# An HGRN2 and RWKV-7 layer on eight cores: norms by full-matrix means, the sample's decays by a repeating transfer, its states cast by transfers

### Which function is being tuned?

```python
def _hgrn2_branch(u_a, lb, hgrn_norm_w, s0):
    ...
    o, S = _gla_chunked(q, k, i, logf, s0)          # S: (B, 4 heads, 128, 128)
    o = o * rsqrt(mean(square(o), axis=-1, keepdims=True) + HGRN_NORM_EPS)   # over 128
    o = o * hgrn_norm_w.reshape(4, 128)
    return o.reshape(B, T, 512) * silu(g), S

def _rwkv7_branch(...):
    ...
    def step(S, xs):                                 # S: (B, 8 heads, 64 value, 64 key)
        rt, wt, kt, vt, kkt, at = xs
        sk = einsum('bhij,bhj->bhi', S, kkt)
        S = S * wt[:, :, None, :] - sk[..., None] * (kkt * at)[:, :, None, :] + vt[..., None] * kt[:, :, None, :]
        return S, einsum('bhij,bhj->bhi', S, rt)
    S, y = lax.scan(step, s0, ...)
    mean = y.mean(-1, keepdims=True)                 # over 64
    var = mean(square(y - mean), axis=-1, keepdims=True)
    yn = (y - mean) * rsqrt(var + GN_EPS)
    ...
```

### Which lines change?

- **Norms.** The mean matrices are 128x128 now, so the sums of squares come out repeated on all 128 rows. Each tile or quarter has its own mean matmul, its own Ln and its own Exp over 128 rows, written over the squares in SBUF. The spreading matmuls are gone and VectorE reads the factor from SBUF. For the keys' norms the spread stays.
- **Decays of the sample.** The selection matrix and the 64x64 matmuls are gone. The decays are written to DRAM (`gd`) and read back per pair of heads, each row repeated over 64 partitions, into one buffer of 128x1024; the transfer for the next pair waits for the product before it. VectorE multiplies a pair's states in one operation.
- **HGRN states of the sample.** Four float buffers instead of two; the bf16 copies are made by casting transfers from DRAM in GpSimd's queue, into two buffers.
- **Order.** All the lists of counts that weave the streams are set anew (SAMPLE_STEPS, DENSE_PARTS, CHAIN_STEPS), and the PSUM banks of the means.

```diff
+    cf[:, F_MEAN64:F_MEAN64 + 128] = same / 64.0
+    cf[:, F_MEAN128:F_MEAN128 + 128] = 1.0 / 128
     for jj in range(4):
-        cf[:, F_MEANT + 8 * jj + 2 * jj:F_MEANT + 8 * jj + 2 * jj + 2] = 1.0 / 128
         for half in range(2):
             cf[2 * jj + half, F_SPREAD8 + 128 * jj + 64 * half:F_SPREAD8 + 128 * jj + 64 * half + 64] = 1.0
-    return c, cf, cs, esel.reshape(64, 1024)
+    return c, cf, cs
...
-
-PROMPT_BANKS = Banks((0, 1), (2, 3), (2, 3), 4, 4, (2, 3), (4, 0), (2, 0), (3, 0), (4, 0), (2, 3), 4, (2, 3), 2)
-SAMPLE_BANKS = Banks((5, 6), (7, 7), (6, 7), 6, 6, (7, 7), (7, 192), (7, 0), (7, 64), (7, 128), (6, 6), 7, (6, 6), 1)
+Banks = collections.namedtuple("Banks", "x kt su att ms n2 pd pa rn bs var gate lag")
+
+PROMPT_BANKS = Banks((0, 1), (2, 3), (2, 3), 4, (4, 2, 3, 4), (4, 0), (2, 0), (3, 0), (4, 0), (2, 3), (0, 1), (2, 3), 2)
+SAMPLE_BANKS = Banks((5, 6), (7, 7), (6, 7), 6, (6,), (7, 192), (7, 0), (7, 64), (7, 128), (6, 6), (7, 7), (6, 6), 1)
...
-SAMPLE_STEPS = ("000040000041001300000100000110100200", "000102110010000110100000100001010000", "010000001011012002013000200002020020", "010001002000220022011103000001010110", "0110201102024101210100")
+SAMPLE_STEPS = ("010020001001000104000000000100200010", "100100000202000110200010000001100101", "002100020001011100020102101012201000", "100001010101040001100020100110000000", "2001011202101030221044")
 DENSE_PARTS = {
...
 }
 CHAIN_STEPS = (
...
 )
...
             A = Arena(ary, YA, 8192)
             B.att = [v4(A.bf(512))]
-            B.rs8, B.sq = A.f32(256), [A.f32(256)]
+            B.sq = [A.f32(256)]
             B.Ei, B.kf = two(A.f32, n), two(A.f32, n)
             A = Arena(ary, 3072)
-            B.s0b, B.vbd, B.csts = v16(A.bf(2048)), v16(A.bf(2048)), A.bf(2048)
-            B.s0f = [v16(YR[0]), v16(YR[1])]
+            s0b, B.vbd, B.csts = v16(A.bf(2048)), v16(A.bf(2048)), A.bf(2048)
+            B.s0b = [s0b, v16(Arena(ary, 4096, 3072).bf(2048))]
+            B.s0f = [v16(YR[0]), v16(YR[1]), v16(ary[:, 4096:6144]), v16(ary[:, 6144:8192])]
             return B
...
-            B.ysq, B.yn, B.t2 = two(A.f32, n), four(A.f32, n), four(A.f32, n)
-            B.rstd8 = A.f32(n)
+            B.ysq, B.yn, B.t2 = four(A.f32, n), four(A.f32, n), four(A.f32, n)
 
         def rwkv_buffers(n):
...
                 sp_keep_x(e, p)
-            for j in range(4):
-                e.wait_ge(*on("hst_dve.s0", j))
-                e.dma_start(out=hg_s[:, j, :, :].rearrange("b k v -> k b v"), in_=HB[SAMPLE].s0f[j % 2]).then_inc(*land(f"o_hgs{j % 2}", *([j] if j < 2 else [])))
-                if j < 2:
-                    sp_hgrn_state_in(e, j + 2)
             for p in (4, 5):
                 name, *key = x_done(0, p)
                 e.wait_ge(*on(name, *key))
                 e.wait_ge(*on(f"kept{p}"))
+                sp_hgrn_state_in(e, p - 2)
+            for j in range(4):
+                e.wait_ge(*on("hst_dve.s0", j))
+                e.dma_start(out=hg_s[:, j, :, :].rearrange("b k v -> k b v"), in_=HB[SAMPLE].s0f[j]).then_inc(*land(f"o_hgs{j}"))
+            for j in (2, 3):
+                e.wait_ge(*on(f"o_hgs{j}"))
             for q in range(4):
                 e.dma_start(out=RB[SAMPLE].s0n[q], in_=swk[:, 2 * q:2 * q + 2, :, :].rearrange("b h i k -> (h i) b k")).then_inc(*land(f"s0n{q}"))
             after_hgrn(e, GR[SAMPLE])
-            e.dma_start(out=RB[SAMPLE].esel[0:64, :], in_=esel_d).then_inc(*land("esel"))
             for p in (2, 3):
                 sp_keep_y(e, p)
+            e.wait_ge(*on("states_act.G_tm"))
+            e.dma_start(out=gd.rearrange("h b k -> b h k"), in_=heads(RB[SAMPLE].G_tm[3:64:4, :])).then_inc(*land("gd"))
+            e.wait_ge(*on("gd"))
+            sp_decay_in(e, 0)
             for q in range(4):
-                e.wait_ge(*on("states_dve.wk", q, 1))
+                e.wait_ge(*on("states_dve.wk", q))
+                if q < 3:
+                    sp_decay_in(e, q + 1)
                 e.dma_start(out=wk_s[:, 2 * q:2 * q + 2, :, :].rearrange("b h i k -> (h i) b k"), in_=RB[SAMPLE].s0n[q]).then_inc(*land(f"o_wks{q}"))
...
 
+        def sp_decay_in(e, q):
+            for par, hs in enumerate((lo64, hi64)):
+                src = gd[2 * q + par:2 * q + par + 1, :, :].rearrange("h b k -> h (b k)").to_broadcast([64, 1024])
+                e.dma_start(out=RB[SAMPLE].decay[hs, :], in_=src).then_inc(*land("decay_in", q, par))
+
...
                     e.dma_start(out=HB[SAMPLE].csts, in_=csts_d).then_inc(*land("csts_h"))
+                    e.wait_ge(*on("g_mm", 0, 3))
+                    e.wait_ge(*on("g_mm", SAMPLE, 3))
+                    e.wait_ge(*on("kept2"))
+                    for j in range(4):
+                        if j >= 2:
+                            e.wait_ge(*on("hst_pe.so", j - 2))
+                        e.dma_start(out=HB[SAMPLE].s0b[j % 2], in_=shg[:, j, :, :].rearrange("b k v -> k b v")).then_inc(*land(f"s0b{j % 2}", j))
                     pool_y_cast(e, 2)
                     pool_y_cast(e, 3)
...
                 e.wait_ge(*on("sq", b, i))
-                m = e.matmul(pst[K.ms][0:8, 0:4 * r], cstf[:, F_MEANT + 8 * i:F_MEANT + 8 * i + 8], B.sq[i][:, 0:4 * r], start=i == 0, stop=i == len(T) - 1)
-            m.then_inc(*inc("ms_mm", b))
-            yield
-            e.wait_ge(*on("rs8", b))
-            if not g.is_s:
-                e.wait_ge(*on("hs_dve.St", 8 * b + 7))
-            for i in T:
-                if i >= 2:
-                    e.wait_ge(*on("ho_dve.x", b, i - 2))
-                e.matmul(pst[K.rb[i % 2]][:, 0:4 * r], spread8(i), B.rs8[0:8, 0:4 * r], start=True, stop=True).then_inc(*inc("rb_mm", b, i))
-                yield
+                if i == 1:
+                    e.wait_ge(*on("hs_dve.St", 8 * b + 7))
+                if i == 3:
+                    e.wait_ge(*on("rs_ln", b, 0))
+                e.matmul(pst[K.ms[i]][:, 0:4 * r], mean128, B.sq[i][:, 0:4 * r], start=True, stop=True).then_inc(*inc("ms_mm", b, i))
+                yield
+            yield
 
 
...
             else:
                 e.wait_ge(*on("chain_dve.H", 8 * b + 7))
             for q in range(4):
                 if q >= K.lag:
-                    e.wait_ge(*on("yc", b, q - K.lag))
+                    e.wait_ge(*(on("yc", b, q - 1) if g.is_s else on("yrs_ln", b, q - 2)))
                     e.wait_ge(*on("post.t2", b, q - K.lag))
                 e.matmul(pst[yc[q % 2]][:, 0:n], cen64, B.y_sb[:, q, 0:n], start=True, stop=True).then_inc(*inc("post_pe.yc", b, q))
                 e.matmul(pst[K.bs[q % 2]][:, 0:n], cst[:, C_ONESBLK:C_ONESBLK + 128], B.pT[:, q, 0:n], start=True, stop=True).then_inc(*inc("post_pe.bs", b, q))
                 yield
-                e.matmul(pst[K.var][0:8, 0:n], cstf[:, F_MEAN8 + 8 * q:F_MEAN8 + 8 * q + 8], B.ysq[q % 2][:, 0:n], start=q == 0, stop=q == 3)._wait_ge(*on("ysq", b, q)).then_inc(*inc("post_pe.var", b, q))
-                yield
-            e.wait_ge(*on("rstd8", b))
-            e.wait_ge(*on("yc", b, 3))
+                e.wait_ge(*on("yc", b, q))
+                if q and g.is_s:
+                    e.wait_ge(*on("yrs_ln", b, q - 1))
+                e.matmul(pst[K.var[q % 2]][:, 0:n], mean64, B.ysq[q][:, 0:n], start=True, stop=True).then_inc(*inc("post_pe.var", b, q))
+                yield
             e.wait_ge(*on("post.t2", b, 3))
             for q in range(4):
                 if q >= K.lag:
                     e.wait_ge(*on("oTb", b, q - K.lag))
-                e.matmul(pst[yc[q % 2]][:, 0:n], spread8(q), B.rstd8[0:8, 0:n], start=True, stop=True).then_inc(*inc("post_pe.rs", b, q))
                 e.matmul(pst[K.gate[q % 2]][:, 0:n], wgu[:, q * 128:(q + 1) * 128], B.sgd[:, 0:n], start=True, stop=True).then_inc(*inc("post_pe.g", b, q))
...
             m.then_inc(*inc("states_pe.y"))
-            e.wait_ge(*on("esel"))
-            esel = B.esel[0:64, :].rearrange("p (b i) -> p b i", b=16)
-            yield
-
-            def decays(q, half):
-                for h, hs in ((2 * q, lo64), (2 * q + 1, hi64)):
-                    for k in range(8):
-                        m = e.matmul(pst[5][hs, k * 64:(k + 1) * 64], esel[:, half * 8 + k, :], B.G_tm[R0, h * 64:(h + 1) * 64], start=True, stop=True)
-                m.then_inc(*inc("states_pe.wk_g", q, half))
-
+            yield
             for q in range(4):
                 if q:
-                    e.wait_ge(*on("states_dve.wk", q - 1, 1))
+                    e.wait_ge(*on("states_dve.wq", q - 1, 1))
                 else:
                     e.wait_ge(*on("y_sb", g.id, 0))
-                decays(q, 0)
                 for h, hs in ((2 * q, lo64), (2 * q + 1, hi64)):
                     e.wait_ge(*on("states_dve.bdk", h))
...
-                decays(q, 1)
                 yield
 
...
             if g.is_s:
-                e.wait_ge(*on("kept2"))
                 for j in range(4):
-                    if j:
```

(95 more changed lines are left out.)

19 lines of the change are left out of this document (7 added, 12 removed).

### What does the profiler show before the change?

One profiled execution on the slowest core, in us unless ns is written; L12 is line 12 of the kernel. 1 busy time (PEld: TensorE's weight loads), 2 busy tenths in 40 slices (PEclk: granted clock), 3 DMA queues, 4 the chain that ended last, 5 costly groups with the idle time before them and its releaser, 6 DMA issues.

```text
span 1664.0 us, 33551 instructions; the slowest of 8 cores (1642.8 to 1664.0 us)
## 1 busy us (share of the span) xinstructions
PE 1438.7 (86%) x13424; PEld 733.8 (44%) x13424; DVE 845.6 (51%) x1517; ACT 741.9 (45%) x1354; POOL 47.5 (3%) x92
## 2 busy tenths in 40 slices
PE   4686567789889988899989999899899999998996
PEld 2332356663344344443434455534444555444442
DVE  2457755445265754336285754363758544633232
ACT  4654455314266623335466434453764354424021
POOL 1000000000000000001000000010000000100000
PEclk9876555558998998799999999899999999998998
DMA  9965640135994765636422421155222311452241
GB/s 200 183 188 133 148 133 28 34 85 146 215 219 123 188 171 128 150 118 216 163 77 101 144 111 53 68 208 181 89 76 94 133 56 40 156 202 76 102 152 57
DMA packets 60837, 214.15 MB, mean 129 GB/s; under 512 B 20624, under 2 KB 29200, under 8 KB 44176
## 3 DMA queue, kind: packets, MB, share of 16 engines
q1 hardware_dynamic: 44384, 126.19, 22.0%
q0 software_dynamic: 12272, 58.56, 17.3%
q10 hardware_dynamic: 4032, 27.26, 5.1%
HBM read 198.13 MB, written 48.44 MB: 148 GB/s over the span
## 4 chain that ended last, share of the span: by engine, by line
PE 73%; DVE 10%; ACT 8%; issue 5%; DMA 3%; SPq 0%; ACTq 0%; DVEq 0%; POOL 0%; POOLq 0%
PE ps L1240 14%; PE ps L1256 14%; PE ps L1164 7%; PE ps L881 5%; PE ps L767 5%; PE ps L1207 3%; PE ps L978 2%; DMA sb_xring<-wbfx 2%; PE ps L1218 2%; PE ps L1109 1%; PE ps L859 1%; PE ps L1055 1%; DVE sb_arx L1799 1%; PE ps L954 1%; PE ps L966 1%
## 5 line engine op out<-in xcount | busy, mean ns | idle before, releaser
L1240 PE MATMUL ps<-sb_hT,sb_yring 128*128 128x512 bf16 x1024 | 250.3, 393 | 0.9 <-ACT sb_hT L1588 0.9
L1256 PE MATMUL ps<-sb_yring,sb_ary 128*128 128x512 bf16 x1024 | 239.4, 385 | 1.2 <-DVE sb_ary L1939 0.7
L1939 DVE TENSOR_TENSOR sb_ary<-sb_ary 128x512 bf16<-128x512 f32 x128 | 87.4, 689 | 133.6 <-ACT sb_ary L1594 133.0
L1594 ACT ACTIVATE sb_ary<-ps 128x512 f32<-128x512 f32 x128 | 75.9, 595 | 175.1 <-PE ps L1240 163.8
L1256 PEld LDWEIGHTS ps<-sb_yring,sb_ary 128*128 128x128 bf16 x1024 | 95.7, 99 | 117.5 <-issue 15.1
L1240 PEld LDWEIGHTS ps<-sb_hT,sb_yring 128*128 128x128 bf16 x1024 | 96.0, 100 | 116.2 <-issue 20.2
L1164 PE MATMUL ps<-sb_hT,sb_yring 128*128 128x512 bf16 x512 | 125.8, 394 | 4.3 <-DVE sb_oT L1834 2.0
L1913 DVE SCALAR_TENSOR_TENSOR sb_ary<-sb_ary,ps 128x512 f32<-128x512 f32 x64 | 43.5, 684 | 111.2 <-PE ps L1207 103.7
L1950 DVE TENSOR_TENSOR sb_ary<-sb_ary,ps 128x512 f32<-128x512 f32 x64 | 43.7, 686 | 109.5 <-PE ps L1256 109.3
L1799 DVE TENSOR_TENSOR sb_arx<-ps,sb_arx 128x512 bf16<-128x512 f32 x80 | 55.2, 690 | 76.3 <-PE ps L978 75.8
L1455 ACT CAST sb_arx<-ps 128x512 bf16<-128x512 f32 x80 | 46.7, 584 | 103.8 <-PE ps L966 103.2
(11 more groups left out here) (415 smaller groups left out, 2475.9 us busy)
## 6 DMA issues: line engine op xcount, KB each, us to landing
sb_yring<-wbf SPq DMA_DIRECT2D x54, 1024.0 KB, 4.9
sb_xring<-wbfx ACTq DMA_DIRECT2D x24, 1024.0 KB, 5.6
sb_yring<-wy POOLq DMA_DIRECT2D x18, 1024.0 KB, 12.0
wbf<-sb_yring SPq DMA_DIRECT2D x18, 1024.0 KB, 7.1
sb_yring<-wbf SPq DMA_DIRECT2D x24, 768.0 KB, 6.2
sb_ary<-xp POOLq DMA_DIRECT2D x16, 512.0 KB, 6.7
y_p<-sb_ary POOLq DMA_DIRECT2D x16, 512.0 KB, 3.3
sb_yring<-wy POOLq DMA_DIRECT2D x8, 768.0 KB, 11.6
```

The costliest lines, as they stand in the source:

```text
L1240: m = e.matmul(p, wu[:, k, (fb % 4) * 128:(fb % 4 + 1) * 128], h[:, k, 0:n], start=k == 0, stop=k == 7)
L1256: m = e.matmul(p, M.aT[:, k, i * 128:i * 128 + r], wd[k // 8][:, k % 8, :], start=k == 0, stop=k == 15)
L1594: e.activation(M.rl[s % 2][:, 0:n], pst[next(bank)][:, 0:n], AF.Relu)._wait_ge(*on("up_mm", b, s)).then_inc(*inc("rl", b, s))
L1939: e.tensor_tensor(M.aT[:, s % 16, 0:n], rl, rl, ALU.mult)._wait_ge(*on("rl", b, s)).then_inc(*inc("aT", b, s))
```

### What were the times without the change?

| what | value |
|---|---|
| median of 3 runs | 1671.63 us (1667.23 to 1678.75) |
| profiled execution, its own time | 1665.59 us |
| its span, slowest core (core 4) | 1664.0 us |
| spans of the eight cores | 1642.8 to 1664.0 us |
| mean granted TensorE clock, die 0, die 1 | 0.886, 0.881 |
| PE busy | 1438.7 us (86%) |
| DVE, ACT busy | 845.6 us (51%), 741.9 us (45%) |
| one ScalarE operation on 128x512 floats (L1594) | 595 ns |
| DVE waits for the post stage's spread (L1055) | 15.4 us in 9 waits |

### Faster or slower?

New time over old: 0.9621, so faster.

The changed kernel takes 1605.84 us (median of 4 runs) against 1669.43 us for the kernel before, a ratio of 0.9621 with a 95% interval of 0.9591 to 0.9651: 64 us or 3.8% faster. The profiled execution's slowest core (core 6) has a span of 1599.7 us; the eight lie between 1574.1 and 1599.7 us.

A forecast was written before the change was run, and what follows sets the result against it. The prediction took TensorE to set the time where the change acts. It summed 33 (spreads) + 18 (decays) + 6 (HGRN states) - 13 (returned costs) = 44 us, giving 1628 us, between 1600 and 1657 us.

The forecast's parts named there:

- The spreads of the eight-row norms: HGRN and post stage: removing both spreads, 42.7 us of matmul in four blocks, was counted as 33 us saved.
- TensorE has little slack in the later blocks: Later blocks: TensorE busy 317.9 of 340 us in one stretch, so removed spreads were taken to pay, 33 us.
- The wide means cost what the eight-row ones did: Mean matmuls of the norms: outputs only get wider, one already 128 rows wide takes 691 ns, so no added cost.
- The decays: Sample's state stage: 26.2 us of matmul and 6.7 us of waits go, transfers of 2.4 to 5.3 us a pair come; 18 us saved.
- The HGRN states: Sample's path: early loads of all four states remove a store and load round trip and four casts; 6 us saved.
- 13 us taken off for what comes back: Returned costs: 12 more activations a block (7 us of ScalarE), possible table loads, longer weight waits where DMA is nearly full.
- strongest way to a slower kernel: Casting transfers and repeated decays in full queues delay the sample's steps, four-part norms stall woven streams: 1690 us; slower given 0.05.

### Why the prediction came out right, and where its terms missed

The forecast was 1628 us, 44 us faster, with a range of 1600 to 1657 us and 0.85 for faster by over 1%. Measured were 1605.84 us, 64 us faster than 1669.43 us. The direction was right and the range held, near its lower end. Three terms that were each too small or wrongly taken off added up in one direction, and the one for the norms was right only because the lists were set anew, which the forecast had not weighed.

**The main cause.** The time went with work that TensorE no longer does, in an order, the new lists of counts, that is set for what is left. Neither is enough alone: the other work with the old lists takes the kernel only from 1669 to 1659 us, and the new lists in the kernel before cost 39 us. In blocks 1 to 3 nearly only the norms and the lists bear on the time (putting back the decays or the state casts changed their sum by 3 and 6 us), and the four combinations were run (us, means of the eight profiled cores; the lower row has the sample's changed work, the upper row that of before):

| blocks 1 to 3 | old lists | new lists |
|---|---|---|
| eight-row norms | 1040 | 1063 |
| full-matrix norms | 1037 | 1013 |

Of the 65 us by these means, 27 us come from these blocks, 36 us from the first period with block 0 and the sample, and 2 us from the tail. When the spreading matmuls were issued again as dead work in the changed kernel, blocks 1 to 3 lost 26 of their 27 us. In the first period the changed kernel lost 32 us when the decays were put back, 14 us with the norms put back and 11 us with the state casts put back; the new lists take back a part of this sum, for in the kernel before they alone made that period 15 us longer.

- **The spreads of the eight-row norms: 33 us counted.** The size was about right. Issued as dead work, these matmuls cost 27 us by the ratios, 31 us by the medians and 38 us in the profiled executions. With the whole norms put back the changed kernel took 1669 us, 64 us more, but that is no price of the spreads: of the 52 us that blocks 1 to 3 lost by it, 25 us are what the new lists cost a kernel with eight-row norms (1065 us against 1040 us before). One Ln and one Exp for four tiles stood in the kernel before as well, where TensorE waited 2.1 us ahead of the spreads; under the new lists it waited 12.5 to 12.8 us.
- **That "TensorE has little slack in the later blocks", so that the matmuls pay.** True only with the lists set anew. With the old ones blocks 1 to 3 gained 3 us in sum from 32 us of spreads removed there (three quarters of 42.7), with the new ones 27 us.
- **The wide means cost what the eight-row ones did.** This held at either clock: a piece takes 592 ns at 2.4 GHz and 1061 ns at 1.2 GHz in both forms of HGRN's mean (medians). In sum the two means took 21.9 and 17.8 us against 17.2 and 17.0 us, mostly since 15 of HGRN's 32 pieces ran at 1.2 GHz against 7 before.
- **The decays: 18 us counted, 30 to 32 us when put back.** This term was mis-sized. The forecast had 33 us of matmuls and waits and took 15 us off for the transfers, which cost next to nothing on the path: each half landed after 4.2 us (median), none stood among the long steps of the chain, and no product waited for one. The time of a pair of heads fell from 16 to 23 us to 10 to 12 us. How much of the 32 us is the new lists' own doing was not isolated.
- **The HGRN states: 6 us counted, 9 to 12 us when put back.** The store, load and cast in a row were 14.6 us, partly covered.
- **13 us taken off for what comes back.** This step failed, and it is the largest part of the 20 us between the forecast and the result: the terms ahead of it come to 32 us for the first period and 25 us for blocks 1 to 3, where 36 and 27 us were measured. The steps of the chain that wait for weights kept their sum (31.5 us before, 30.2 us after, means of eight cores, and the longest 18.3 and 18.1 us, again at a DMA share of 0.96). The further table loads did not come, 45 before and 45 after. With the old lists both came: 40 us for weights on the chain, and 55 loads. The forecast had no term for the order and so could not see that this depends on it.
- **The clock had no term of its own.** In the profiled executions 67 us less were spent at 1.2 GHz. By the pieces above the same work takes a little over half the time at 2.4 GHz, so at most 34 of the 65 us are the clock's; that is an estimate from above, as part of that time were the decays, which all ran at 1.2 GHz and are gone. In blocks 1 to 3, where no decays ever were, it is 27 us less at 1.2 GHz and so at most 14 of 27 us. In the changed kernel the granted clock is 0.93 where the weights stream in (TensorE busy 43.6 of 50 us) and 0.97 in the period of block 2 (291 of 315 us). In the state stage of the kernel before it was 0.59, at 41.4 of 50 us busy, much of it with 64x64 matmuls in float. The Trainium skill says in "TensorE: Matmul & The Clock Gate", section "What's actually happening", that "the default state is throttled, and activity releases the throttle". The stretches at 0.93 and 0.97 agree with it; why the state stage stood at 0.59 was not isolated by a run.

The forecast's strongest way to a slower kernel was casting transfers and decays held up in full queues, and split norms that stall the woven streams. Neither happened with the new lists. With the old ones both did in part: a casting transfer stood in the chain for 31 us, and TensorE waited 13.1 us for the Ln of the post stage.

### What carries over to other kernels?

In a kernel whose streams are woven in a fixed order, a saving on the busiest engine is worth what the order lets through: here 0.5% with the old order and 3.8% with the new one, and the new order by itself lost 2.3%. Test a saving with the order set for it. Undoing it in that same order overstates its price, since the order then fits the old instructions badly: the norms put back cost 52 us in blocks 1 to 3, where the whole change had brought 27 us. Work added that nothing waits for gave the better price there, 26 us. When one activation is cut into four, look at what other functions run between the four: with the old lists a Ln and Exp that came to stand between two Tanh brought two table loads of 1.28 us each. The Trainium skill gives the rule in "ScalarE: Activation LUTs", section "Table sets: the hidden batching unit": Ln and then Exp need one load, and calls are to be batched by set; the trace agrees, with a load ahead of each Ln that follows a Tanh and none ahead of the Exp behind it.

### What was not expected of the hardware?

- The same float matmul piece (8 rows in, 128x512 out) had means from 683 ns, as dead work, to 909 ns, with the norms put back, through the share of pieces that ran at 1.2 GHz (13 and 29 of 64). Waits of 12.8 us ahead of the spreads went with 11 us more in them; that the waits brought the lower clock is likely and was not isolated.
- Transfers that repeat a row of 4 KB over 64 partitions, 256 KB each, landed after 3.4 to 6.1 us, in and around a stretch with a DMA share of 0.59. Before, the same was done for all pairs by 26 us of matmul, with 25 us of weight loads beside it.
- The same casting transfers of 512 KB landed after a median of 13.9 us with the new lists and 20.3 us with the old ones, and with the old ones the first of them stood in every core's chain for 28 to 37 us.
